# The short convolution's three taps on ScalarE and VectorE instead of TensorE, a later Silu with three buffers, and two banks for the b projection

**Profile.** The page is one execution under the profiler, slowest core; times in us unless marked ns, Lnnn a source line. Parts: engine busy times, 40 slices in busy tenths (PEclk is TensorE's granted clock), DMA queues, the critical chain, the costliest instruction groups (busy, mean ns, idle before and its releaser), DMA issues.

```text
span 765.2 us, 11293 instructions; the slowest of 8 cores (757.1 to 765.2 us)
## 1 busy us (share of the span) xinstructions
PE 724.0 (95%) x3972; PEld 333.5 (44%) x3972; DVE 272.5 (36%) x451; ACT 233.8 (31%) x483; POOL 95.8 (13%) x171
## 2 busy tenths in 40 slices
PE   3787799899999999999999999999999999999996
PEld 1343344344444454444444444444444444444442
DVE  3156163155554786121212125553212121213333
ACT  5444443255334664111111123322111111112111
POOL 3401000010100323222221110000111111100000
PEclk9999799999999999999999999999999999999998
DMA  8979545444312899967775531111545555401111
GB/s 205 244 170 177 142 110 122 106 71 70 68 29 42 155 194 173 177 109 115 122 113 83 77 62 48 41 50 67 99 72 74 76 82 76 63 1 56 55 56 55
DMA packets 38535, 74.78 MB, mean 98 GB/s; under 512 B 4417, under 2 KB 14785, under 8 KB 38482
## 3 DMA queue, kind: packets, MB, share of 16 engines
q0 software_dynamic: 21600, 44.57, 36.3%
q1 hardware_dynamic: 16882, 29.50, 13.3%
HBM read 99.70 MB, written 10.53 MB: 144 GB/s over the span
## 4 chain that ended last, share of the span: by engine, by line
PE 88%; DMA 4%; ACT 3%; DVE 2%; issue 2%; SPq 1%; DVEq 0%; ACTq 0%
PE bank L346 56%; PE bank L561 20%; PE bank L518 6%; PE bank L398 3%; DMA sb_g4mem<-gd 2%; PE bank L353 1%; PE bank L487 1%; DMA sb_y<-x 1%; ACT sb_zb L593 1%; DVE sb_xnT L782 1%; ACT sb_tmpA L616 0%; SPq L321 0%; ACT L599 0%; DVE sb_gt L799 0%; DVE sb_zb L772 0%
## 5 line engine op out<-in xcount | busy, mean ns | idle before, releaser
L346 PE MATMUL bank<-sb_xn2T,sb_wr 128*128 128x512 bf16 x1408 | 304.2, 379 | 0.0
L346 PEld LDWEIGHTS bank<-sb_xn2T,sb_wr 128*128 128x128 bf16 x1408 | 137.8, 98 | 166.1
L561 PE MATMUL bank<-sb_w_down,sb_actb 128*128 128x512 bf16 x704 | 153.4, 379 | 0.0
L951 DVE TENSOR_TENSOR sb_actb<-bank,sb_sring 128x512 bf16<-128x512 f32 x88 | 60.9, 692 | 237.1 <-PE bank L346 236.4
L737 ACT ACTIVATE sb_sring<-bank 128x512 f32<-128x512 f32 x88 | 52.6, 598 | 243.1 <-PE bank L346 243.1
L561 PEld LDWEIGHTS bank<-sb_w_down,sb_actb 128*128 128x128 bf16 x704 | 68.6, 98 | 81.4
L346 PE MATMUL bank<-sb_xnT,sb_wr 128*128 128x512 bf16 (+1 forms) x448 | 88.4, 351 | 1.8 <-DVE sb_y L901 1.8
L346 PE MATMUL bank<-sb_xnT,sb_w_out 128*128 128x512 bf16 (+1 forms) x320 | 62.3, 346 | 7.9 <-DVE sb_gt L799 4.3
L346 PEld LDWEIGHTS bank<-sb_xnT,sb_wr 128*128 128x128 bf16 x448 | 38.7, 98 | 49.5 <-issue 6.5
L223 POOL DMA_DIRECT2D sb_wr<-w_gate x44 | 23.2, 528 | 279.4 <-PE bank L346 279.4
L518 PE MATMUL bank<-sb_w_out,sb_y 128*128 128x512 bf16 x256 | 56.9, 379 | 0.1
(11 more groups left out here) (87 smaller groups left out, 463.4 us busy)
## 6 DMA issues: line engine op xcount, KB each, us to landing
sb_wr<-w_gate POOLq DMA_DIRECT2D x44, 256.0 KB, 3.4
sb_wr<-w_up POOLq DMA_DIRECT2D x44, 256.0 KB, 4.3
sb_g4mem<-gd SPq DMA_DIRECT2D x64, 135.0 KB, 3.6
sb_y<-x SPq DMA_DIRECT2D x16, 512.0 KB, 10.6
sb_h<-x POOLq DMA_DIRECT2D x16, 512.0 KB, 7.3
out<-sb_h SPq DMA_DIRECT2D x16, 512.0 KB, 2.6
sb_w_down<-w_down POOLq DMA_DIRECT2D x22, 256.0 KB, 6.3
sb_wr<-w_in POOLq DMA_DIRECT2D x12, 256.0 KB, 5.7
```

Source lines behind the costliest of these rows:

```text
L346: mm = pe.matmul(bank[:, 0:ncol], w[:, k, :], src[:, k, col0:col0 + ncol], start=(k == 0), stop=(k == KD - 1))
L561: mm = pe.matmul(banks[bank_d(g) + dh][:, :], actb[:, f, j * 128:(j + 1) * 128], w_down[:, f, dh * 512:(dh + 1) * 512], start=(f == 0), st ...
L951: dve.tensor_tensor(out=actb[:, f, t2 * 512:(t2 + 1) * 512], in0=bank_u(n)[:, :], in1=sring[n % 2][:, :], op=ALU.mult).then_inc(s_act, 1)
```

**Timings so far.**

- median of 3 runs: 767.69 us (765.44 to 790.21)
- profiled execution: 766.82 us
- span of its slowest core (cores: 757.1 to 765.2): 765.2 us
- TensorE busy: 724.0 us (95%)
- VectorE busy: 272.5 us (36%)
- ScalarE busy: 233.8 us (31%)
- the stage of the change, slowest core: about 148 to 245 us of the span

**Task.**

```python
def mixer(xn, w_in, conv_a_w, conv_b_w, conv_b_bias, ln_b_gain, ln_b_bias, w_out):
    h = jnp.einsum("btd,de->bte", xn, w_in)
    b_gate, c_gate, h_a, glu_val, glu_gate = jnp.split(
        h, [W_A, 2 * W_A, 3 * W_A, 3 * W_A + W_B], axis=-1)
    y_a = b_gate * causal_depthwise_conv(c_gate * h_a, conv_a_w)      # 3 taps, 512 channels
    g = glu_val * jax.nn.sigmoid(glu_gate)
    z = causal_depthwise_conv(g, conv_b_w) + conv_b_bias.astype(g.dtype)   # 31 taps
    y_b = jax.nn.silu(layer_norm(z, ln_b_gain, ln_b_bias))
    y = jnp.concatenate([y_a, y_b], axis=-1)
    return jnp.einsum("bte,ed->btd", y, w_out)

def reference(...):                       # h is x with 16 meta tokens in front
    mix = mixer(rms_norm(h, pre_mix_norm), ...)
    h = h + rms_norm(mix, post_mix_norm)
    ff = swiglu(rms_norm(h, pre_ffn_norm), w_gate, w_up, w_down)   # d_ff = 2816
    h = h + rms_norm(ff, post_ffn_norm)
    return h[:, N_META:, :]
```

**Change tried.** The diagonal weights and the matmuls with them are gone. ScalarE makes the last tap straight from `ca_bf` into `tmpB` (`tap`), and VectorE adds the other two in place (`taps`), as two operations of which the second waits for the first; the product with b follows as before. The b projection alternates between two banks (4 and 5), since bank 5 is no longer the convolution's. The layer norm's Silu of a unit is issued by ScalarE one unit later, and the buffers between VectorE and that Silu are three (`acc[p % 3]`) and not two. ScalarE's order in a unit is now the tap first, then the copy of the next unit's c. The declarations of `diag3` and of the semaphores `s_b3`, `s_b3c` and `s_d3` are left out below; `s_tap`, `s_tap1` and `s_tap0` are new.

```diff
@@ -475,18 +474,9 @@
                     conv(15)
                 if tg == 0:
                     chunk_landed(pe, C_A + 3 * cc + 2)
-                if m >= 1:
-                    pe.wait_ge(s_ya, m)
-                proj(banks[4], wring[(C_A + 3 * cc + 2) % NWR], xnT, NMETA + tg * 512, 512, s_bb)
-                pe.wait_ge(s_d3, cc + 1)
-                pe.wait_ge(s_ca, 5 * cc + tg + 2)
-                pe.wait_ge(s_cah, m + 1)
-                if m >= 1:
-                    pe.wait_ge(s_b3c, m)
-                for k in range(3):
-                    mm = pe.matmul(banks[5][:, :], diag3[cc % 2][:, k, :], ca_bf[m % 2][:, k:k + 512],
-                                   start=(k == 0), stop=(k == 2))
-                mm.then_inc(s_b3, 1)
+                if m >= 2:
+                    pe.wait_ge(s_ya, m - 1)
+                proj(banks[4 + m % 2], wring[(C_A + 3 * cc + 2) % NWR], xnT, NMETA + tg * 512, 512, s_bb)
                 if 1 <= m <= 4:
                     ln_sums(m - 1)
 
@@ -512,7 +502,6 @@
                 pe.wait_ge(s_ca, 20)
             else:
                 pe.wait_ge(s_ya, 16)
-                pe.wait_ge(s_b3c, 16)
             for dh in range(2):
                 for k in range(KD):
                     mm = pe.matmul(banks[2 * (i % 3) + dh][:, :], y[:, k, i * 128:(i + 1) * 128],
@@ -674,8 +663,16 @@
         def ln_silu(p):
             lt, lc = p // 4, p % 4
             act.wait_ge(s_lmul, p + 1)
-            act.activation(out=y[:, 4 + lc, lt * 512:(lt + 1) * 512], in_=acc[p % 2][:, :], func=AF.Silu,
+            act.activation(out=y[:, 4 + lc, lt * 512:(lt + 1) * 512], in_=acc[p % 3][:, :], func=AF.Silu,
                            scale=parT[:, lc, 4:5], bias=parT[:, lc, 5:6]).then_inc(s_yb, 1)
+
+
+        def tap(m):
+            act.wait_ge(s_ca, 5 * (m // NG) + m % NG + 2)
+            if m >= 1:
+                act.wait_ge(s_ya, m)
+            act.activation(out=tmpB[:, :], in_=ca_bf[m % 2][:, 2:514], func=AF.Copy,
+                           scale=parT[:, m // NG, 2:3]).then_inc(s_tap, 1)
 
         def ch_unit(m):
             if m % NG == 0:
@@ -688,19 +685,18 @@
         conv_out(14)
         for cc in range(4):
             for tg in range(NG):
-                if 4 * cc + tg + 1 < NU:
-                    ch_unit(4 * cc + tg + 1)
                 m = 4 * cc + tg
+                tap(m)
+                if m + 1 < NU:
+                    ch_unit(m + 1)
                 if m == 0:
                     conv_out(15)
-                act.wait_ge(s_b3, m + 1)
-                if m >= 1:
-                    act.wait_ge(s_ya, m)
-                act.activation(out=tmpB[:, :], in_=banks[5][:, :], func=AF.Copy).then_inc(s_b3c, 1)
                 if 1 <= m <= 4:
                     ln_std(m - 1)
-                for p in ln_pieces(m):
+                for p in ln_pieces(m - 1):
                     ln_silu(p)
+        for p in ln_pieces(NU - 1):
+            ln_silu(p)
 
 
         def post_stats(p, bank0, dst, SH, ST, STD):
@@ -849,7 +845,8 @@
                 return
             m = 4 * cc + t - 1
             if m >= 2:
-                dve.wait_ge(s_b3, m - 1)
+                dve.wait_ge(s_tap, m - 1)
+                dve.wait_ge(s_ya, m - 1)
                 dve.wait_ge(s_cah, m)
             dve.tensor_tensor(out=ca_bf[m % 2][:, 2:514], in0=banks[2 + n % 2][:, :], in1=tmpA[n % 2][:, :],
                               op=ALU.mult).then_inc(s_ca, 1)
@@ -870,35 +867,40 @@
             lt, lc = p // 4, p % 4
             dve.wait_ge(s_mean, lt + 1)
             dve.wait_ge(s_rstd, lt + 1)
-            if p >= 2:
-                dve.wait_ge(s_yb, p - 1)
-            dve.tensor_tensor(out=acc[p % 2][:, :], in0=zb[:, lc, lt * 512:(lt + 1) * 512], in1=mean_v[lt],
+            if p >= 3:
+                dve.wait_ge(s_yb, p - 2)
+            dve.tensor_tensor(out=acc[p % 3][:, :], in0=zb[:, lc, lt * 512:(lt + 1) * 512], in1=mean_v[lt],
                               op=ALU.subtract).then_inc(s_lsub, 1)
             dve.wait_ge(s_lsub, p + 1)
-            dve.tensor_tensor(out=acc[p % 2][:, :], in0=acc[p % 2][:, :], in1=rstd_v[lt],
+            dve.tensor_tensor(out=acc[p % 3][:, :], in0=acc[p % 3][:, :], in1=rstd_v[lt],
                               op=ALU.mult).then_inc(s_lmul, 1)
 
         dve.wait_ge(d_par, 16)
+
+        def taps(m):
+            dve.wait_ge(s_tap, m + 1)
+            dve.wait_ge(s_cah, m + 1)
+            dve.scalar_tensor_tensor(out=tmpB[:, :], in0=ca_bf[m % 2][:, 1:513], scalar=parT[:, m // NG, 1:2],
+                                     in1=tmpB[:, :], op0=ALU.mult, op1=ALU.add).then_inc(s_tap1, 1)
+            dve.wait_ge(s_tap1, m + 1)
+            dve.scalar_tensor_tensor(out=tmpB[:, :], in0=ca_bf[m % 2][:, 0:512], scalar=parT[:, m // NG, 0:1],
+                                     in1=tmpB[:, :], op0=ALU.mult, op1=ALU.add).then_inc(s_tap0, 1)
+
         def ch_unit(m):
-            cc, tg = m // NG, m % NG
-            if tg == 0:
-                if cc >= 2:
-                    dve.wait_ge(s_b3, 4 * (cc - 2) + 4)
-                dve.tensor_tensor(out=diag3[cc % 2][:, :, :], in0=ident_b[:, :].unsqueeze(1).broadcast_to([128, 3, 128]),
-                                  in1=parT[:, cc, 0:3].unsqueeze(2).broadcast_to([128, 3, 128]),
-                                  op=ALU.mult).then_inc(s_d3, 1)
-                ch(cc, 0)
-            ch(cc, tg + 1)
+            if m % NG == 0:
+                ch(m // NG, 0)
+            ch(m // NG, m % NG + 1)
 
         ch_unit(0)
         for cc in range(4):
             for tg in range(NG):
-                if 4 * cc + tg + 1 < NU:
-                    ch_unit(4 * cc + tg + 1)
                 m = 4 * cc + tg
-                dve.wait_ge(s_b3c, m + 1)
+                taps(m)
+                if m + 1 < NU:
+                    ch_unit(m + 1)
+                dve.wait_ge(s_tap0, m + 1)
                 dve.wait_ge(s_bb, m + 1)
-                dve.tensor_tensor(out=y[:, cc, tg * 512:(tg + 1) * 512], in0=banks[4][:, :],
+                dve.tensor_tensor(out=y[:, cc, tg * 512:(tg + 1) * 512], in0=banks[4 + m % 2][:, :],
                                   in1=tmpB[:, :], op=ALU.mult).then_inc(s_ya, 1)
                 if 1 <= m <= 4:
                     ln_var(m - 1)
```

More of the change, by code:

```diff
@@ L120, in build_nc @@
     ca_bf = [xn[i][:, 0:514] for i in range(2)]
-    diag3 = [xn[i][:, 514:898].rearrange("p (k e) -> p k e", k=3) for i in range(2)]
     m1.close()
@@ L156, in build_nc @@
     s_l1, s_l2 = sem("s_l1"), sem("s_l2")
-    s_bc, s_bh, s_bb, s_b3 = sem("s_bc"), sem("s_bh"), sem("s_bb"), sem("s_b3")
+    s_bc, s_bh, s_bb = sem("s_bc"), sem("s_bh"), sem("s_bb")
     s_mix, s_tr2 = sem("s_mix"), sem("s_tr2")
@@ L163, in build_nc @@
     s_mean, s_msq, s_lstd = sem("s_mean"), sem("s_msq"), sem("s_lstd")
-    s_cact, s_b3c, s_yb = sem("s_cact"), sem("s_b3c"), sem("s_yb")
+    s_cact, s_tap, s_yb = sem("s_cact"), sem("s_tap"), sem("s_yb")
     s_psq, s_pstd, s_fsq, s_fstd, s_silu = sem("s_psq"), sem("s_pstd"), sem("s_fsq"), sem("s_fstd"), sem("s_silu")
@@ L169, in build_nc @@
     s_glu, s_zs, s_zz = sem("s_glu"), sem("s_zs"), sem("s_zz")
-    s_var, s_rstd, s_d3, s_ca, s_cah, s_ya = (sem("s_var"), sem("s_rstd"), sem("s_d3"), sem("s_ca"), sem("s_cah"),
-                                              sem("s_ya"))
+    s_var, s_rstd, s_ca, s_cah, s_ya = sem("s_var"), sem("s_rstd"), sem("s_ca"), sem("s_cah"), sem("s_ya")
+    s_tap1, s_tap0 = sem("s_tap1"), sem("s_tap0")
     s_lsub, s_lmul = sem("s_lsub"), sem("s_lmul")
```

**Forecast.** The prediction took TensorE to bound the kernel where the change acts. Diagonal matmuls (10.4 us) and the hand-off wait (1.8 us) summed to 12.2 us less; it forecast 755.2 us, range 751.5 to 760.0.

**After the run.** The kernel now needs 1.3% less time.

The kernel after the change took 757.98 us (median of 5 runs), against 768.14 us before (also 5 runs; the 767.69 us further up is the median of the first 3). The ratio is 0.9873, 95% interval 0.9837 to 0.9910: 9.8 us less, between 6.9 and 12.5 us. The ratio and its interval leave out two of the five runs of each kernel, in which the cores of one die showed a lower granted clock than the others and the time was 778 to 791 us. The kernel is faster, by less than 2%. The profiled execution took 757.98 us, its slowest core 756.3 us (cores: 746.1 to 756.3).

What follows compares the result with a forecast made beforehand.

Steps and rivals of the forecast that it cites:

- TensorE time of the 48 diagonal matmuls: Short-convolution units: removing three diagonal matmuls, 0.65 us in each of 16 units, takes 10.4 us off the path.
- VectorE's work in a unit: Units: with two added operations of at most 0.75 us each, VectorE needs about 4.9 us against TensorE's 5.18.
- ScalarE's tap: Units: ScalarE reads a tap instead of the bank, in the same shape, so about 0.60 us stays 0.60.
- the one on the second bank: End of the units: a second bank lets the last two b projections run without a hand-off, giving back 1.8 us.
- I count nothing: Tail after the last b projection: shortens a little, but TensorE is then busy with the output projection; no gain counted.
- The strongest way to be wrong: Units: single tap buffer ties VectorE and ScalarE into a serial loop, about 6.3 us against 5.83; kernel about 773 us.

**Why the prediction was right, and what it sized wrongly.**

The measured 757.98 us lies 2.8 us above the predicted 755.2 us and inside its range of 751.5 to 760.0 us; the whole measured gain was 9.8 us (6.9 to 12.5) against a predicted 12.2 us. (12.2 us off the 767.69 us before are 755.5 us; no term stands for the other 0.3 us.)

Two stretches of the trace are compared below. "The units" runs from the last matmul of the 31-tap convolution to the first of the output projection: 91.7 us before, 79.4 us after. "The output projection" runs from there to the first matmul of the feed-forward network: 59.1 us before, 60.4 us after. Together they went from 150.8 to 139.8 us.

**The main cause is the TensorE time of the 48 diagonal matmuls.** The prediction took 0.65 us for the three of a unit, 10.4 us for 16 units, from the chain of waits, where TensorE ran back to back. With three matmuls of the same size put back into each unit of the kernel after the change, with nobody waiting for them, the stretch of the units went from 79.4 to 89.8 us: 10.4 us to the tenth. With the output projection, which then took 59.7 us, both stretches grew by 9.7 us. The kernel took 766.3 us (ratio 0.9978, 0.9958 to 0.9997, to the kernel before), so nearly all of the gain was gone. In the chain 24 matmuls of 512 columns take 5.18 us, 216 ns each. The record of 379 ns overlaps its neighbours and would have given 18 us. By the Trainium skill, page "TensorE: Matmul & The Clock Gate", section "Back-to-back issue gap", the isolated gap of a matmul is N / 2.4 + 2.5 ns at the full clock, 216 ns at N = 512, and the trace agrees with that figure. For a stream of weight loads and matmuls the same section puts about 131 ns at N = 512, by which the 48 matmuls would be worth 6.3 us, an estimate; this stream has a weight load for each matmul, and the 216 ns and the 10.4 us are what it measured.

**VectorE and ScalarE took over the work at no cost inside the units**, as the prediction held. It estimated VectorE's work in a unit at 4.9 us against TensorE's 5.18. Measured, VectorE was 88% busy between 178 and 228 us (56% before), which is about 4.6 us in 5.18, an estimate; the two taps took 747 and 751 ns (it had put at most 750), and TensorE waited for no other engine in the units. With VectorE's taps left out altogether the units took the same 79.4 to 79.5 us.

**ScalarE's tap was sized too small, without effect.** The prediction kept it at 0.60 us, as the bank copy that it replaces; it took 718 ns. By the Trainium skill, page "ScalarE: Activation LUTs", section "What ACT_TABLE_LOAD costs", an ACTIVATE with immediate scale and bias takes 186 + 0.833 N ns and each per-partition pointer operand adds about 93 ns: 613 and 706 ns at N = 512, estimated. The trace agrees within 15 ns: the copy with immediates took 598 ns, the tap with its weight as a pointer 718 ns.

**The term of the sum that failed is the one on the second bank, with "I count nothing" for the end of the units.** The prediction gave the second bank 1.8 us, the wait of the last b projection for the product of the unit before. That wait did go: the units fell by 12.3 us, close to the 12.2 us of the sum. But the prediction also held that the tail after the last b projection shortens and that TensorE is busy with the output projection anyway. TensorE can start there with three pairs of banks, 48 matmuls; the fourth row block needs the first pair again and so waits for the first post-norm (`sb_h`), and that stands behind the rest of the units' work on the other engines. This is the timeline of the kernel after the change from the start of the output projection on: VectorE's last tap (L886) and last product (L903), ScalarE's last Silu (L666) and the first statistics (L706), then the post-norm (L922) and TensorE again (start, length, engine, operation, idle before):

```profile
228.94 10.52 PE L507 MATMUL bank<-sb_w_out,sb_y 128*128 128x512 bf16 x47
...
230.35 0.75 DVE L886 SCALAR_TENSOR_TENSOR sb_tmpB<-sb_xn,sb_parT,sb_tmpB 128x512 f32<-128x512 bf16 x1
231.27 0.69 DVE L903 TENSOR_TENSOR sb_y<-bank,sb_tmpB 128x512 bf16<-128x512 f32 x1 [0.17 <-DVE sb_tmpB L886]
...
234.85 0.81 ACT L666 ACTIVATE sb_y<-sb_sq,sb_parT 128x512 bf16<-128x512 f32 x1 [0.58 <-DVE sb_sq L875]
235.81 0.60 ACT L706 ACTIVATE sb_h<-bank 128x512 f32<-128x512 f32 x1
...
239.28 1.41 DVE L922 SCALAR_TENSOR_TENSOR sb_h<-bank,sb_stats,sb_gain_b 128x512 f32<-128x512 f32 x2
...
240.84 5.34 PE L507 MATMUL bank<-sb_w_out,sb_y 128*128 128x512 bf16 x24 [1.38 <-DVE sb_h L922]
```

The first statistics of the post-norm (L706) start 6.9 us after the output projection does (235.81 - 228.9), and TensorE waits 1.4 us. In the kernel before it was 5.6 us (244.64 - 239.0), without a wait. That gave back 1.3 us of the 12.3. With VectorE's taps left out, the statistics start after 5.1 us, TensorE does not wait, and the output projection takes 58.8 instead of 60.4 us (the kernel took 754.93 us). With the b projection in one bank again the kernel took 756.35 us: the last b projection waited 0.9 us for the product and TensorE then only 0.3 us in the output projection; both stretches together took the same 139.8 us as with two banks. So the second bank was worth nothing on the whole: the end is set by VectorE's queue of taps, product and norm pieces. The 1.8 us wait of the kernel before was longer because it also held ScalarE's copy of the convolution's bank, and that went with the diagonal matmuls. This is the chain of the kernel before at its end (start, us, what):

```profile
234.24 0.66 PE bank L487 x3
235.04 0.61 ACT sb_tmpB L699
235.81 0.70 DVE sb_y L901
236.51 0.14 issue
236.65 1.89 PE bank L346 x8
...
244.64 0.07 ACT sb_h L710
```

**The rest of the difference is not of the change.** The two stretches sum to 11.0 us less on the cores of the kernel after than on those of the kernel before, within 0.1 us. The time up to the units, in which TensorE has the same instructions in both kernels, is 139 to 150 us on different cores (144.4 us on average before, 143.2 us after), and the slowest core decides: between the two profiled executions it was 2.2 us longer after. The measured 9.8 us has an interval of 6.9 to 12.5 us that holds 11.0.

**The strongest way to be wrong comes true once the Silu stands in its own unit.** The prediction named a serial loop from product over ScalarE's tap and the norm pieces to the next product, about 6.3 us a unit and 773 us for the kernel. As named it did not hold: in the kernel after the change ScalarE makes its tap beside VectorE's norm piece, and one unit goes from product to product in 227.48 - 222.71 = 4.77 us, 0.50 us of which VectorE waits for TensorE (start, length, engine, operation, idle before):

```profile
222.71 0.68 DVE L903 TENSOR_TENSOR sb_y<-bank,sb_tmpB 128x512 bf16<-128x512 f32 x1
...
227.48 0.69 DVE L903 TENSOR_TENSOR sb_y<-bank,sb_tmpB 128x512 bf16<-128x512 f32 x1 [0.50 <-PE bank L345]
```

With the Silu back in its own unit and two buffers there is such a loop, with the Silu as a link that the prediction's loop did not have: VectorE's norm piece, ScalarE's Silu, then its tap, then VectorE's taps. A unit with one norm piece then takes 5.96 us on VectorE, 1.70 us of it idle behind ScalarE's Silu and tap. The units take 91.2 to 91.3 us instead of 79.4, the output projection 66.6 to 68.1 us instead of 60.4, and the kernel 775.53 us, 0.7% to 1.1% slower than before the change. So the later Silu, which looks like a detail of the change, decides whether moving the taps pays. Order and number of buffers were undone together. VectorE's idle time in such a unit stands before its taps and none before its norm pieces, which speaks for the order alone; it was not run apart.

**What to carry to other kernels.**

Where TensorE runs back to back, price small matmuls by what the chain shows and not by their records: three of them were 0.65 us of the path in each unit here, and taking them away gave just that in the units. That held because the whole unit of the receiving engine, hand-offs and all, stayed under TensorE's. Put the operation that the other engine waits for ahead of work that itself waits in the same in-order queue: undoing that, with the third buffer, cost 17.6 us here. And before counting a removed wait as gain, follow the last unit to the next stage's first reused buffer. The backlog of the slower engines arrived there in this kernel, as a wait of 1.4 us.

**What the runs showed of the hardware that was not expected.**

In the kernel after the change the eight cores agreed within 0.1 us on stretches of 79 and 459 us that TensorE bounds, while the time up to them, with the same code on each core, differed by 8 to 10 us from core to core. In that first part the granted TensorE clock between 80 and 100 us was 0.81 on the lowest core and 1.00 on the highest. A change of 1.3 us could therefore be read from the traces of one execution, though the kernel's time varies by more.

Waits of a few microseconds were followed by a stretch at the lower clock. In the kernel with the Silu back in its own unit, TensorE waited 3.2 and 3.6 us in the units on the slowest core, and behind each wait the granted clock was at the lower of its two levels (0.50, 1.2 GHz) for some 3 us before it was back at 1.00. In the output projection, behind the 5.1 us wait, it was 0.50 from 256 to 260 us and 0.71 on average from 256 to 266 us. There the cores differed again, 66.6 to 68.1 us. In the kernel after the change the granted clock stayed at 1.00 through the 1.4 us wait and behind it, from 237 to 260 us.
